# Part buffer 0 of the expert stage and the halves of tokens and results exchange their places in SBUF

## The chip, the cores and the metric

One core of one Trainium2 chip runs the kernel. The metric is the device time of one execution in microseconds (us), as the median of several runs. The engines are TensorE (PE; its weight loads are shown as PEld), VectorE (DVE), ScalarE (ACT), GpSimd (POOL) and SyncE (SP, which only issues the loads here).

## What is computed

Two layers of a diffusion backbone, for 128 context tokens and 128 latent tokens with 1024 channels in float32. Each layer has a mixer and a channel mixer. The channel mixer is a dense SwiGLU in layer 0, and in layer 1, where the change lies, a choice of 2 of 8 experts:

```python
def _swiglu(h, wg, wu, wd):
    return (jax.nn.silu(h @ wg) * (h @ wu)) @ wd

# D_MODEL = 1024, FF_EXPERT = 3584, N_EXPERTS = 8, 256 tokens
gates = jnp.sum(jax.nn.one_hot(top_i, N_EXPERTS) * top_w[..., None], axis=1)
for e in range(N_EXPERTS):
    y = y + gates[:, e:e + 1] * _swiglu(t, wg[e], wu[e], wd[e])
```

## The kernel before

**Stages.** The mixer of layer 0 comes first, then its dense SwiGLU (some 370 to 570 us), the mixer of layer 1, and from about 910 us to the end a loop over the eight experts. For each expert the kernel gathers its tokens (at most 128 of the 256) with a matmul, multiplies them with all its weights, and adds the result back to the tokens with another matmul, the scatter.

**Split operands.** A float32 operand is taken as a high half in the format float32r plus the rest, the low half. A product is three matmuls in float32r: high x high, high x low and low x high (L853, L854 and L855 in `split_mm`). The tokens are the stationary operand (128 x 128, loaded into the array), the weights are the moving one (128 x 512, streamed).

**Weights on their way.** SyncE loads 1 MB pieces into slots 0, 1 and 2 of the tensor `ring` (a slot is 4096 float32 a partition). ScalarE copies a *part*, half a slot, to its high half (L1411, `expert_high`), VectorE subtracts to make its low half (L2275, `expert_low`), and TensorE multiplies. The halves of part j go to part buffer j % 3, which `e_part` hands out to all three engines. An expert has 42 parts (EQ), each used by 12 matmuls: j = 0 to 27 are gate and up, 28 to 41 are down. Since 42 is a multiple of 3, part j has the same buffer in all experts.

**Places.** SBUF tensors are laid out in the order in which they are declared: `ring` first (slots 0 to 3), then `x`, `hT`, the constants `cst` and smaller ones, and `arena` last. `STr`, the matrix of the scatter, lies in `hT`. The names `ring_r` and `arena_r` are slot 3 and the front of the arena seen as float32r. Slot 3 takes loads in the earlier stages, but none in the loop over experts: there it is part buffer 0, the high half in its first 2048 elements and the low half in the next. Part buffers 1 and 2 are `arena_r[:, 0:8192]`. Further in the arena lie the halves of the gathered tokens (`hg_hi`, `hg_lo`, at 8192), of the activated product (`eT_hi`, `eT_lo`, at 10240), which the down stage has as stationary operand, and of the down product (`yd_hi`, `yd_lo`, at 20992), which the scatter has as moving operand (L1252, L1253).

**What an expert is on TensorE.** Gate/up and down parts in a row. Behind the second part stands the scatter of the expert before, with a few small matmuls (`ST`, L1298 and L1301). Behind each further fourth gate/up part (j = 5, 9, ... 25), and once more in the down stage ahead of j = 32, stand four transposes of activated tokens (`turn`, L1269), and ahead of j = 34 the gather of the next expert's tokens (L1241). So seven gate/up parts and two down parts come behind something other than a part.

**Order.** Every engine's order is written out by hand and waits are on semaphores with fixed counts. `part_lo` lets TensorE start a part and SyncE reload a slot, `part_used` and `bank_full` let ScalarE write a part buffer again. The dense stage works alike with parts of half the size (12 matmuls each as well, six for either group of tokens): two of its four part buffers lie in slot 3, two at the front of the arena.

Of the kernel before, what the change touches and what calls it, by code (L numbers as in the profile page):

```python
# [32 lines left out]
D = 1024  # L33
# [297 lines left out]
EHALF = W // 2  # L331
# [18 lines left out]
def build(nc, a, outs):  # L350

    y_prompt, y_sample, new_k, new_v, new_state = outs
    with ExitStack() as ctx:
# [73 lines left out]

        ring_r = nc.alloc_sbuf_tensor_at("ring_r", [P, W], F32R, offset=nc.lookup_mloc(ring).addr + 4 * 3 * W)
        arena_r = nc.alloc_sbuf_tensor_at("arena_r", [P, 23040], F32R, offset=nc.lookup_mloc(arena).addr)
        hg_hi, hg_lo = arena_r[:, 8192:9216], arena_r[:, 9216:10240]  # L430
        yd_hi, yd_lo = arena_r[:, 20992:22016], arena_r[:, 22016:23040]
        STr = nc.alloc_sbuf_tensor_at("STr", [P, G * P], F32R, offset=nc.lookup_mloc(hT).addr + 4 * 1536)
        eT_hi, eT_lo = arena_r[:, 10240:13824], arena_r[:, 13824:17408]

# [22 lines left out]
        def e_part(j):  # L457

            s = j % EPARTS
            b = ring_r[:, 0:2 * EHALF] if s == 0 else arena_r[:, (s - 1) * 2 * EHALF:s * 2 * EHALF]  # L460
            return b[:, 0:EHALF], b[:, EHALF:2 * EHALF]

        ps = ctx.enter_context(nc.psum_tensor("ps", [P, NB, 512], F32))
# [294 lines left out]
        def _(pe):  # L758
# [502 lines left out]
            def experts(p):  # L1261
                with pe.Fori(0, EXPERTS) as e:
# [9 lines left out]
                    for i in range(EC):  # L1272
                        gu = [(e_claim(p, E, "G", i), 0), (e_claim(p, E, "U", i), 512)]
                        for q in range(4):
                            j = 4 * i + q
                            if i == 0 and q % 2 == 0:
                                e_await_copied(pe, p, E, "hg", q // 2, back=1)
                            pe.wait_ge(part_lo, E * EQ + (PART_BASE + j + 1))
                            w_hi, w_lo = e_part(j)
                            for c in range(2):  # L1280
                                k = 2 * q + c
                                ks = slice(k * P, (k + 1) * P)
                                inss = split_mm([(o_, slice(D * c + n, D * c + n + 512)) for o_, n in gu], hg_hi[:, ks], hg_lo[:, ks],
                                                w_hi, w_lo, k == 0, k == KD - 1)
                            if q < 3:
                                inss[1].then_inc(part_used, 1)
                            if q == 1 and i:
                                turn(i - 1)
                            elif q == 1:
                                for n in range(2):  # L1290
                                    e_await_copied(pe, p, E, "D", n, back=1)
                                for g in range(G):
                                    for n in range(2):
                                        ins = scatter(g, n)
                                ins.then_inc(scattered, 1)
                                o_ = e_claim(p, E, "ST")
                                for g in range(G):
                                    mm(o_[:, 256:257], S[:, g * P:(g + 1) * P], wsel[:, g:g + 1], start=(g == 0),  # L1298
                                       stop=(g == G - 1), skip_group_check=True)
                                for g in range(G):  # L1300
                                    ins = tr(o_[:, g * P:(g + 1) * P], S[:, g * P:(g + 1) * P], ident)  # L1301
                                e_full(ins, "ST")
                        e_full(inss[0], "G", i), e_full(inss[1], "U", i)
                    ds = [(e_claim(p, E, "D", 0), slice(0, 512)), (e_claim(p, E, "D", 1), slice(512, 1024))]
                    for i in range(EC):
                        if i == TAIL:
                            turn(EC - 1)
                        if i == GATHER:
                            pe.wait_ge(sel_ready, E + 2)
                            for h in range(2):  # L1310
                                gather(h, e_claim(p, E, "hg", h))
                        e_await_copied(pe, p, E, "T", i)
                        for q in range(2):
                            j = 2 * EUIDX["d", i] + q
                            pe.wait_ge(part_lo, E * EQ + (PART_BASE + j + 1))
                            w_hi, w_lo = e_part(j)
                            for c in range(2):
                                f = 4 * i + 2 * q + c
                                fs, cs = slice(f * P, (f + 1) * P), slice(c * D, (c + 1) * D)
                                inss = split_mm(ds, eT_hi[:, fs], eT_lo[:, fs], w_hi[:, cs], w_lo[:, cs], f == 0, f == 4 * EC - 1)  # L1320
                            if j < EQ - 1:
                                inss[1].then_inc(part_used, 1)
# [26 lines left out]
        def _(sc):  # L1349
# [56 lines left out]
            def expert_high(p, E, j):  # L1406
                s_ = (j // 2) % XRING
                if j % 2 == 0:
                    sc.wait_ge(w_loaded[s_], E * (32 * EUPER[s_]) + (16 * UBASE[s_] + 32 * (j // 2 // XRING + 1)))
                await_part_free(sc, p, E, j)  # L1410
                act_(e_part(j)[0], raw_part(j), ACT.Copy).then_inc(part_hi, 1)  # L1411
# [961 lines left out]
```

## Time and profile before

| | us |
|---|---|
| median of 3 runs | 1942.04 |
| lowest, highest | 1940.99, 1943.09 |
| profiled execution | 1941.47 |
| its span in the trace | 1939.2 |

| engine | busy in the span, us | share |
|---|---|---|
| TensorE | 1871.1 | 96% |
| VectorE | 1401.3 | 72% |
| ScalarE | 1089.8 | 56% |
| GpSimd | 29.9 | 2% |

The span is the traced part of the profiled execution; 2.3 us lie around it. A matmul counts as busy from its start to the end of its results, so matmuls overlap: one lasts some 390 ns, the next starts some 230 ns after it. How fast TensorE goes is therefore read from the distances between starts, in the timeline. The timeline joins equal neighbours into one row ("x2"), whose start is that of the first.

### The profile page before, as it was taken

To read this page: it belongs to the slowest core of one execution; us is meant where nothing else is said; L and a number is where in the kernel's file an instruction comes from. 1 tells how busy PE (TensorE), PEld (TensorE's weight loads), DVE (VectorE), ACT (ScalarE), POOL (GpSimd) and SP (SyncE) were. 2 spreads that over 40 slices of the span, in tenths; PEclk is the share of its full clock that TensorE was granted. 3 is DMA by queue.
4 is the path that set the end of the run, shared out by engine and by line. 5 is a ranking of instruction groups with operands and counts; after the bars stand their busy time and mean duration, and the time that the engine had idled before them with its cause. 6 is when DMAs were issued, how large, how long until landed. Compare 5 with 4: busy or idle time off the path is not lost.

```text
span 1939.2 us, 24178 instructions
## 1 busy us (share of the span) xinstructions
PE 1871.1 (96%) x9097; PEld 1406.5 (73%) x9097; DVE 1401.3 (72%) x1420; ACT 1089.8 (56%) x1031; POOL 29.9 (2%) x53
## 2 busy tenths in 40 slices
PE   4999999999989999998999999999999999999995
PEld 1885554677868855546888888888888888888884
DVE  1575853644566677536988888879889798898886
ACT  2453332444444433325777777777677776777773
POOL 1000010000000000100000000000000000000000
PEclk9999999999989999999999999999999999999998
DMA  9766444576565653525999999999999999999992
GB/s 352 261 214 211 151 149 161 199 260 217 196 217 211 234 180 132 179 87 205 355 369 325 369 342 352 365 327 366 338 354 368 339 354 345 349 367 344 349 366 108
DMA packets 231135, 531.71 MB, mean 274 GB/s; under 512 B 7832, under 2 KB 10448, under 8 KB 231072
## 3 DMA queue, kind: packets, MB, share of 16 engines
q1 hardware_dynamic: 227024, 520.78, 74.2%
q0 software_dynamic: 3168, 9.80, 1.6%
q8 instruction: 42, 0.69, 0.1%
q10 hardware_dynamic: 880, 0.27, 0.1%
q14 instruction: 21, 0.17, 0.0%
HBM read 528.20 MB, written 2.62 MB: 274 GB/s over the span
## 4 chain that ended last, share of the span: by engine, by line
PE 95%; DVE 2%; issue 1%; DMA 1%; ACT 0%; ACTq 0%; POOL 0%; DVEq 0%; POOLq 0%
PE ps L853 20%; PE ps L854 20%; PE ps L855 20%; PE ps L783 16%; PE ps L840 2%; PE ps L817 2%; PE ps L804 2%; PE ps L806 2%; PE ps L807 2%; PE ps L1241 2%; PE ps L1269 1%; DMA arena<-in_cv_w 1%; PE ps L1109 1%; PE ps L962 0%; PE ps L993 0%
## 5 line engine op out<-in xcount | busy, mean ns | idle before, releaser
L2275 DVE TENSOR_TENSOR arena_r<-ring,arena_r 128x2048 fp32r<-128x2048 f32 x224 | 512.4, 2292 | 96.8 <-ACT arena_r L1411 95.2
L1411 ACT ACTIVATE arena_r<-ring 128x2048 fp32r<-128x2048 f32 x225 | 431.1, 1916 | 84.3 <-PE ps L855 84.3
L853 PE MATMUL ps<-arena_r 128*128 128x512 f32 x1128 | 446.7, 396 | 8.2 <-DVE arena_r L1775 6.4
L854 PE MATMUL ps<-arena_r 128*128 128x512 f32 x1128 | 441.1, 391 | 0.0
L855 PE MATMUL ps<-arena_r 128*128 128x512 f32 x1128 | 364.1, 390 | 0.0
L2275 DVE TENSOR_TENSOR ring_r<-ring,ring_r 128x2048 fp32r<-128x2048 f32 x113 | 259.0, 2292 | 42.3 <-ACT ring_r L1411 40.2
L853 PEld LDWEIGHTS ps<-arena_r 128*128 128x128 f32 x1128 | 213.1, 189 | 55.4 <-issue 8.3
L855 PEld LDWEIGHTS ps<-arena_r 128*128 128x128 f32 x1128 | 212.8, 189 | 45.3
L854 PEld LDWEIGHTS ps<-arena_r 128*128 128x128 f32 x1128 | 213.0, 189 | 44.0
L1411 ACT ACTIVATE ring_r<-ring 128x2048 fp32r<-128x2048 f32 x113 | 216.5, 1916 | 45.1 <-PE ps L855 45.1
L853 PE MATMUL ps<-ring_r,arena_r 128*128 128x512 f32 (+1 forms) x592 | 235.4, 398 | 2.4 <-DVE arena_r L2270 1.7
L854 PE MATMUL ps<-ring_r,arena_r 128*128 128x512 f32 (+1 forms) x592 | 231.9, 392 | 0.0
L783 PE MATMUL ps<-ring,hT 128*128 128x512 f32 x512 | 226.1, 596 | 0.2
L855 PE MATMUL ps<-ring_r,arena_r 128*128 128x512 f32 (+1 forms) x592 | 193.0, 394 | 0.0
L783 PEld LDWEIGHTS ps<-ring,hT 128*128 128x128 f32 x512 | 95.0, 190 | 117.5 <-issue 117.4
L1775 DVE TENSOR_TENSOR arena_r<-ring,arena_r 128x1024 fp32r<-128x1024 f32 (+1 forms) x98 | 116.9, 1202 | 84.2 <-ACT arena_r L1397 83.4
L1397 ACT ACTIVATE arena_r<-ring 128x1024 fp32r<-128x1024 f32 (+1 forms) x98 | 101.2, 1041 | 131.4 <-PE ps L855 86.4
L1356 ACT ACTIVATE arena<-ps 128x512 f32<-128x512 f32 (+1 forms) x122 | 68.0, 594 | 180.8 <-PE ps L783 97.5
L853 PEld LDWEIGHTS ps<-ring_r,arena_r 128*128 128x128 f32 x592 | 111.5, 188 | 32.3 <-issue 7.0
L855 PEld LDWEIGHTS ps<-ring_r,arena_r 128*128 128x128 f32 x592 | 111.2, 188 | 26.4
L854 PEld LDWEIGHTS ps<-ring_r,arena_r 128*128 128x128 f32 x592 | 111.3, 188 | 24.5 <-issue 0.2
L1660 ACT ACTIVATE arena_r<-ps 128x512 fp32r<-128x512 f32 x92 | 54.0, 597 | 82.5 <-PE ps L1269 71.9
(238 smaller groups left out, 1905.3 us busy)
## 6 DMA issues: line engine op xcount, KB each, us to landing
ring<-in_moe_w_gate SPq DMA_DIRECT2D x113, 1024.0 KB, 5.1
ring<-in_moe_w_up SPq DMA_DIRECT2D x113, 1024.0 KB, 7.4
ring<-in_moe_w_down SPq DMA_DIRECT2D x112, 1024.0 KB, 6.4
ring<-in_w_in SPq DMA_DIRECT2D x28, 2048.0 KB, 8.2
ring<-in_w_mod SPq DMA_DIRECT2D x24, 2048.0 KB, 8.8
ring<-in_ffd_w_gate SPq DMA_DIRECT2D x5, 2048.0 KB, 13.3
ring<-in_ffd_w_up SPq DMA_DIRECT2D x5, 2048.0 KB, 7.8
ring<-in_ffd_w_down SPq DMA_DIRECT2D x5, 2048.0 KB, 7.7
```

What stands on the lines that cost most here:

```text
L783: ins = mm(o_[:, 0:n], lhs(k), w[:, k, n0:n0 + n], start=(k == 0), stop=(k == ks - 1))
L804: mm(o_, w_hi[:, ws], h_hi[:, ks], start=(k == 0 and c % 2 == 0), stop=False, skip_group_check=True)
L806: mm(o_, w_hi[:, ws], hm_lo[:, ks], start=False, stop=False, skip_group_check=True)
L853: mm(o_, hi, w_hi[:, n], start=start, stop=False)
L854: mm(o_, hi, w_lo[:, n], start=False, stop=False)
L855: return [mm(o_, lo, w_hi[:, n], start=False, stop=stop) for o_, n in pairs]
L1356: free(act_(out, bank(name) if src is None else src, func, **kw), *name)
L1397: act_(early_part(j)[0][:, 0:n], slot(SLOT[UIDX[name]])[:, first_:first_ + n], ACT.Copy).then_inc(part_hi, 1)
L1411: act_(e_part(j)[0], raw_part(j), ACT.Copy).then_inc(part_hi, 1)
L1660: act_(out, ebank(name), ACT.Copy).then_inc(act_hi, 1)
L1775: V.tensor_tensor(w_lo[:, 0:n], slot(SLOT[UIDX[name]])[:, first_:first_ + n], w_hi[:, 0:n].bitcast(F32), ALU.subtract).then_inc(part_lo, 1)
L2275: V.tensor_tensor(w_lo, raw_part(j), w_hi.bitcast(F32), ALU.subtract).then_inc(part_lo, 1)
```

## The change

Part buffer 0 leaves slot 3. Its high half goes to the arena at 8192, its low half to the arena at 20992, each 2048 elements, where the halves of the gathered tokens and of the down product were. Those four blocks of 1024 elements go to slot 3. All sizes, instructions, their order and their waits stay.

```diff
-        hg_hi, hg_lo = arena_r[:, 8192:9216], arena_r[:, 9216:10240]
-        yd_hi, yd_lo = arena_r[:, 20992:22016], arena_r[:, 22016:23040]
+        hg_hi, hg_lo, yd_hi, yd_lo = (ring_r[:, i * D:(i + 1) * D] for i in range(4))
...
         def e_part(j):
 
             s = j % EPARTS
-            b = ring_r[:, 0:2 * EHALF] if s == 0 else arena_r[:, (s - 1) * 2 * EHALF:s * 2 * EHALF]
+            if s == 0:
+                return arena_r[:, 8192:8192 + EHALF], arena_r[:, 20992:20992 + EHALF]
+            b = arena_r[:, (s - 1) * 2 * EHALF:s * 2 * EHALF]
             return b[:, 0:EHALF], b[:, EHALF:2 * EHALF]
```

The built programs show which tensors each instruction names: behind `<-` stand the operands of a matmul, and one name alone means that both lie in that tensor. Lines behind the edit are one higher in the changed kernel. TensorE in the gate/up stage, the end of a part of buffer 0 and the start of the next part, which is in buffer 1; before:

```order
2560 L853 MATMUL ps<-ring_r,arena_r 128x512
2561 L854 MATMUL ps<-ring_r,arena_r 128x512
2562 L853 MATMUL ps<-ring_r,arena_r 128x512
2563 L854 MATMUL ps<-ring_r,arena_r 128x512
2564 L855 MATMUL ps<-ring_r,arena_r 128x512 x2
2565 L1278 REGISTER_ALU
2566 L853 MATMUL ps<-arena_r 128x512
2567 L854 MATMUL ps<-arena_r 128x512
```

and in the changed kernel:

```order
2560 L854 MATMUL ps<-arena_r,ring_r 128x512
2561 L855 MATMUL ps<-arena_r,ring_r 128x512
2562 L854 MATMUL ps<-arena_r,ring_r 128x512
2563 L855 MATMUL ps<-arena_r,ring_r 128x512
2564 L856 MATMUL ps<-arena_r,ring_r 128x512 x2
2565 L1279 REGISTER_ALU
2566 L854 MATMUL ps<-arena_r,ring_r 128x512
2567 L855 MATMUL ps<-arena_r,ring_r 128x512
```

The moving weights of buffer 0 are in the arena now, and the stationary tokens of all gate/up parts are in slot 3. TensorE in the down stage, the last matmuls of part j=33 (buffer 0) and the gather behind it; before:

```order
2667 L854 MATMUL ps<-ring_r,arena_r 128x512
2668 L853 MATMUL ps<-ring_r,arena_r 128x512
2669 L854 MATMUL ps<-ring_r,arena_r 128x512
2670 L855 MATMUL ps<-ring_r,arena_r 128x512 x2
2671 L1309 REGISTER_ALU
2672 L1241 MATMUL ps<-hT,arena 128x128 x8
```

and in the changed kernel:

```order
2667 L855 MATMUL ps<-arena_r 128x512
2668 L854 MATMUL ps<-arena_r 128x512
2669 L855 MATMUL ps<-arena_r 128x512
2670 L856 MATMUL ps<-arena_r 128x512 x2
2671 L1310 REGISTER_ALU
2672 L1242 MATMUL ps<-hT,arena 128x128 x8
```

In the down stage both operands of every part lie in the arena now.

## Rows read from the trace of the kernel before

**Rows 1.** The page: the slices' GB/s, and the chain that ended last by engine.
```profile
GB/s 352 261 214 211 151 149 161 199 260 217 196 217 211 234 180 132 179 87 205 355 369 325 369 342 352 365 327 366 338 354 368 339 354 345 349 367 344 349 366 108
...
PE 95%; DVE 2%; issue 1%; DMA 1%; ACT 0%; ACTq 0%; POOL 0%; DVEq 0%; POOLq 0%
```
**Rows 2.** Busy us of each engine in a stretch: PE, PEld, DVE, ACT, POOL, clock, DMA, GB/s.
```profile
1200.00:1400.00 200.00, 200.00 (x930) 164.74 (x929) 171.74 (x101) 145.57 (x99) 0.00 (x0) 1.00 0.96 349
```
**Rows 3.** Groups from 900 us on: busy us, mean ns | idle before, its releaser.
```profile
L2275 DVE TENSOR_TENSOR arena_r<-ring,arena_r 128x2048 fp32r<-128x2048 f32 x224 | 512.4, 2292 | 96.8 <-ACT arena_r L1411 95.2 <-issue 0.4
L1411 ACT ACTIVATE arena_r<-ring 128x2048 fp32r<-128x2048 f32 x225 | 431.1, 1916 | 84.3 <-PE ps L855 84.3
...
L854 PE MATMUL ps<-arena_r 128*128 128x512 f32 x896 | 350.5, 391 | 0.0
...
L2275 DVE TENSOR_TENSOR ring_r<-ring,ring_r 128x2048 fp32r<-128x2048 f32 x113 | 259.0, 2292 | 42.3 <-ACT ring_r L1411 40.2
...
L1411 ACT ACTIVATE ring_r<-ring 128x2048 fp32r<-128x2048 f32 x113 | 216.5, 1916 | 45.1 <-PE ps L855 45.1
...
L854 PE MATMUL ps<-ring_r,arena_r 128*128 128x512 f32 x448 | 176.9, 395 | 0.0
...
L1253 PE MATMUL ps<-arena_r,STr 128*128 128x512 f32 x36 | 14.3, 396 | 0.0
```
**Rows 4.** Timeline of TensorE, second expert, j=1 to j=4: start us, us, instruction.
```profile
1041.07 0.39 PE L1252 MATMUL ps<-arena_r,STr 128*128 128x512 f32 x1
...
1041.53 0.40 PE L1252 MATMUL ps<-arena_r,STr 128*128 128x512 f32 x1
1041.77 0.40 PE L1253 MATMUL ps<-arena_r,STr 128*128 128x512 f32 x1
...
1042.93 0.50 PE L1298 MATMUL ps<-hT 128*128 128x1 f32 x4
...
1043.47 0.48 PE L853 MATMUL ps<-arena_r 128*128 128x512 f32 x1
...
1046.32 0.40 PE L853 MATMUL ps<-ring_r,arena_r 128*128 128x512 f32 x1
...
1049.14 0.40 PE L853 MATMUL ps<-arena_r 128*128 128x512 f32 x1
...
1051.90 0.39 PE L853 MATMUL ps<-arena_r 128*128 128x512 f32 x1
```
**Rows 5.** Timeline of TensorE, same expert: starts of j=6, 7, 8, 9, 10, 11.
```profile
1054.98 0.48 PE L853 MATMUL ps<-ring_r,arena_r 128*128 128x512 f32 x1
...
1057.86 0.39 PE L853 MATMUL ps<-arena_r 128*128 128x512 f32 x1
...
1060.61 0.39 PE L853 MATMUL ps<-arena_r 128*128 128x512 f32 x1
...
1063.33 0.40 PE L853 MATMUL ps<-ring_r,arena_r 128*128 128x512 f32 x1
...
1066.49 0.48 PE L853 MATMUL ps<-arena_r 128*128 128x512 f32 x1
...
1069.35 0.39 PE L853 MATMUL ps<-arena_r 128*128 128x512 f32 x1
```
**Rows 6.** Timeline of TensorE, third expert: start and end of its scatter.
```profile
1166.42 0.39 PE L1252 MATMUL ps<-arena_r,STr 128*128 128x512 f32 x1
...
1168.29 0.50 PE L1298 MATMUL ps<-hT 128*128 128x1 f32 x4
```
**Rows 7.** Timeline of TensorE, dense stage: slot 3 from 398.53, arena from 404.15.
```profile
398.53 0.40 PE L853 MATMUL ps<-ring_r,arena_r 128*128 128x512 f32 x1
...
401.35 0.39 PE L853 MATMUL ps<-ring_r,arena_r 128*128 128x512 f32 x1
...
404.15 0.40 PE L853 MATMUL ps<-arena_r 128*128 128x512 f32 x1
...
409.63 1.47 PE L817 MATMUL ps<-cst,arena 128*128 128x128 f32 x12
```

## The prediction

> **What bounds the kernel now.** Start with the chain of work that ended last: 95% of the span is TensorE [rows 1]. Then the engine table of a stretch in the expert loop: TensorE is busy 200.00 of 200 us at the full granted clock (1.00, the 2.4 GHz level), VectorE 171.74, ScalarE 145.57, and the DMA engines move 349 GB/s [rows 2]. The groups of instructions of that loop say who waits for whom: ScalarE's splits are idle 84.3 and 45.1 us, ended by TensorE's L855, and VectorE's wait for ScalarE [rows 3]. Nobody holds TensorE up. So in this loop time is the number of matmuls times the distance from one start to the next, and only what alters that distance alters the time, one for one.
>
> The change touches no count, no order and no wait; it moves operands. So the question is whether the distance depends on where they lie, and the starts in the timeline answer that. Twelve matmuls make one part. Part j=8 has weights and tokens in the arena: 1060.61 to 1063.33, 2.72 us, 0.2267 us each [rows 5]. Part j=3 streams its weights from the ring's slot 3, its tokens lie in the arena: 1046.32 to 1049.14, 2.82 us, 0.235 each [rows 4]. The part behind it, all arena again, takes 2.76 us (1049.14 to 1051.90) [rows 4]: leaving the slow pairing costs another 0.04. The dense stage, with other loads, another order and parts half as long, says the same: 24 matmuls from slot 3 take 5.62 us (398.53 to 404.15), their last 12 take 2.80 (from 401.35), the 24 from the arena behind them 5.48 (404.15 to 409.63), which is 24 x 0.2267 plus 0.04 [rows 7]. The same sits in the mean durations: L854 takes 391 ns in the arena and 395 with slot 3 [rows 3].
>
> **Which operand does it?** After the change the gate/up matmuls stream from the arena and have their tokens, the stationary operand, in slot 3: the pairing turned round. Only one place of this trace has the stationary operand outside the arena while the moving one is inside, in this number format: the scatter of results, L1252 and L1253, with STr in hT. Its eight matmuls take 1.86 us (1041.07 to 1042.93) and in the next expert 1.87 (1166.42 to 1168.29): 0.2325 to 0.2338 each, not 0.2267 [rows 4, 6], and L1253 lasts 396 ns [rows 3]. The first two already take 0.46 (to 1041.53 [rows 4]) behind an arena part, so they have not inherited it. I read from this: it is slow when one operand is in the arena and the other in the tensors ahead of it, whichever is which.
>
> The Trainium skill, "SBUF — State Buffer", section "Who interferes with whom", says that TensorE never waits for another user of SBUF; taken as the whole story on where a TensorE operand lies, it would make this change worth 0 us. Rows 4 and 7 show a price of place all the same, 2.82 against 2.72 us a part; whether that is a wait on somebody no row shows.
>
> **The change part by part, for one expert.** There are 42 parts, j = 0 to 41; buffer 0 has j = 0, 3, ... 39. The first 28 are gate/up, the last 14 down.
> Besides the steady prices, I need that of a part right behind a turn, the scatter or the gather, where TensorE changes to short matmuls and back. Slot 3 behind a turn: 1054.98 to 1057.86, 2.88 us. Arena behind a turn: 1066.49 to 1069.35, 2.86 [rows 5]; behind the scatter: 1043.47 to 1046.32, 2.85 [rows 4]. I use 2.88 and 2.85.
> - Gate/up before. Buffer 0 has 10 parts, 8 x 2.82 + 2 x 2.88 = 28.32. Buffer 1 has 9, 7 x 2.76 + 2 x 2.85 = 25.02. Buffer 2 has 9, 6 x 2.72 + 3 x 2.85 = 24.87. Together 78.21 us.
> - Gate/up after: all 28 parts are of the mixed pairing. The price of a steady part is bounded by 2.72 (the stationary place costs nothing) and 12 x 0.24 = 2.88 (the longest distance in the scatter, 1041.53 to 1041.77 [rows 4]). I take 12 x 0.2338 = 2.805, from the scatter, the row that has this pairing [rows 6]; the dense stage's settled 2.80 and the loop's 2.82 lie around it. Seven parts stand behind a turn or the scatter, and there the mixed pairing paid 0.06 more than its steady 2.82, or 0.08 more than 2.80, so 2.885: 21 x 2.805 + 7 x 2.885 + 0.02 for coming in = 79.12 us. **+0.91 us.**
> - Down before: 4 x 2.82, then 4 x 2.76 + 2.85, then 4 x 2.72 + 2.85 = 38.90 us. After, eT and all three buffers are in the arena: 12 x 2.72 + 2 x 2.85 + 0.04 for leaving the mixed stage = 38.38. **-0.52 us.**
> - Scatter: yd goes to slot 3 and STr stays in hT, both outside the arena. No row shows that pairing; between 8 x 0.2267 = 1.81 and 1.87. I take the pure price, **-0.05 us**, and its whole range is 0.4 us in eight experts.
> - ScalarE and VectorE write part 0 into the arena instead of the slot: 1916 ns and 2292 ns in both places [rows 3], so 0. Their writes of hg and yd into slot 3 are eight short ones an expert, off the critical path with 54 us of ScalarE and 28 us of VectorE idle in 200 [rows 2]. The loads go where they went, and no queue is passed by anything.
> - Turns, gather, the dense stage and both mixers keep their places: 0.
>
> Sum: 0.91 - 0.52 - 0.05 = +0.34 us an expert, **+2.7 us** in eight. The profiled run took 1941.47 us (span 1939.2), so 1944.2; that run lies 0.57 below the median of the three, 1942.04. I say **1944.5**. What gate/up loses and what down wins nearly cancel: the slow pairing moves from 14 parts of 42 to 28, but two or three clean entries and exits go too. Steady prices of 2.80 and 2.82 give +2 and +6, that is 1943 to 1948: the likeliest case's own range.
>
> **Rivals.**
> 1. *The stationary place costs nothing*, and the scatter is slow for another reason (its accumulation over four banks). Gate/up then takes 21 x 2.72 + 7 x 2.85 = 77.07, -1.14 us; with the rest -1.71 an expert, **-13.7 us: 1928**. For it: all long slow stretches have the moving operand in the slot. Against it: the scatter [rows 4, 6]. The loads would have to come 1.4% faster than 349 GB/s [rows 2], which a slice of the page at 369 GB/s allows [rows 1]. 12%.
> 2. *It costs part of that*, some 0.231 a matmul: 336 x 8 x -0.0028 = -7.5, so **-5 us: 1937**. 10%.
> 3. *It costs more, and the kernel is slower.* The scatter changes its weights once in eight matmuls, gate/up every two or four. If the price comes with each fetch of weights from slot 3, a distance of 0.237 gives 28 x 0.039 = +1.09 more an expert, **+11 us: 1953**; at 0.24 it is +19. The time is over 0.2% slower from a distance of 0.2343 on, only 0.0005 above my value, so part of my own case falls here too. Against it: in the ring parts the moving operand changes with each matmul, and their distance is no larger than the scatter's. 12%.
> 4. *Place decides nothing*, the slow parts are slow by their turn in the rotation: no change, **1942**. The dense stage, with four buffers in rotation instead of three, speaks against it [rows 7]. The rule of the Trainium skill quoted above would end here too. 4%.
>
> The remaining 62% are my forecast. A change of 0.2% (3.9 us) is about what a measurement of this kernel can tell from none. Within it lie 47 of my 62, 4 of rival 4 and 3 of rival 2: **54%**. Slower: 15 of mine and 12 of rival 3: **27%**. Faster: rival 1 and most of rival 2: **19%**. The range 1937 to 1954 takes in my case, rival 4, nearly all of rival 3 and half of rival 2, and leaves out rival 1: 82%.
>
> **What will show it.** In the timeline of the loop, a gate/up part of buffers 1 and 2 must go from 2.72 to about 2.80 us, one of buffer 0 stay near 2.81, and all steady down parts be 2.72 (the first one 2.76). The scatter shows whether two operands outside the arena are fast together. In the mean durations, the group with tokens in slot 3 must be near 396 ns; at 391 rival 1 has it, above 400 rival 3. One expert should take 125.7 us from scatter to scatter, against 125.35 (1041.07 to 1166.42) [rows 4, 6]. Wrong altogether would be an idle TensorE in the loop, or splits of ScalarE or VectorE with other durations than 1916 and 2292 ns.

## The result

The changed kernel takes 1946.63 us (median of 12 runs, 1944.94 to 1947.75), the kernel before in the same runs 1942.03 (1940.24 to 1943.13). The ratio is 1.0025, with a 95% interval of 1.0017 to 1.0033: 4.6 us slower. The profiled execution's span is 1944.4 us, 5.2 more than before (one execution of each).

TensorE is still the bound. Two lines of the page of the changed kernel's profile show it: the first section (busy us, share, instructions) and the chain that ended last, against [rows 1].

```profile
PE 1874.3 (96%) x9097; PEld 1407.7 (72%) x9097; DVE 1402.0 (72%) x1420; ACT 1089.9 (56%) x1031; POOL 29.8 (2%) x53
...
PE 95%; DVE 2%; DMA 1%; SPq 1%; issue 1%; ACT 0%; POOL 0%; DVEq 0%; POOLq 0%; ACTq 0%
```

The same stretch of the expert loop as in [rows 2] (PE, PEld, DVE, ACT, POOL, clock, DMA, GB/s):

```profile
1200.00:1400.00 200.00, 200.00 (x926) 164.26 (x925) 171.74 (x101) 145.46 (x100) 0.00 (x0) 1.00 0.96 351
```

TensorE has no idle time in this stretch, at the full granted clock, and the stretch holds 926 matmul records in place of 930: each takes a little longer. Nothing else has become late. The groups of the changed kernel from 900 us on, against [rows 3] (busy us, mean ns, idle before):

```profile
L2276 DVE TENSOR_TENSOR arena_r<-ring,arena_r 128x2048 fp32r<-128x2048 f32 x337 | 770.3, 2292 | 142.7 <-ACT arena_r L1412 134.8 <-issue 0.4
L1412 ACT ACTIVATE arena_r<-ring 128x2048 fp32r<-128x2048 f32 x338 | 646.6, 1916 | 129.3 <-PE ps L856 129.3
...
L855 PE MATMUL ps<-arena_r,ring_r 128*128 128x512 f32 x896 | 355.0, 396 | 0.0
...
L855 PE MATMUL ps<-arena_r 128*128 128x512 f32 x448 | 174.5, 389 | 0.0
...
L1254 PE MATMUL ps<-ring_r,STr 128*128 128x512 f32 x36 | 14.1, 391 | 0.0
```

The splits of ScalarE and VectorE keep 1916 and 2292 ns and wait as before. The gate/up matmuls, with their tokens in slot 3, are at 396 ns now, the down matmuls at 389, and the scatter, both of whose operands lie outside the arena now, fell from 396 to 391. The distances between starts say the same. Here is TensorE's timeline in the second expert: the scatter from 1042.44 to 1044.27, then the starts of parts j = 2, 3, 4, 5, against [rows 4]:

```profile
1042.44 0.39 PE L1253 MATMUL ps<-ring_r,STr 128*128 128x512 f32 x1
...
1044.27 0.50 PE L1299 MATMUL ps<-hT 128*128 128x1 f32 x4
...
1044.80 0.48 PE L854 MATMUL ps<-arena_r,ring_r 128*128 128x512 f32 x1
...
1047.69 0.40 PE L854 MATMUL ps<-arena_r,ring_r 128*128 128x512 f32 x1
...
1050.50 0.39 PE L854 MATMUL ps<-arena_r,ring_r 128*128 128x512 f32 x1
...
1053.31 0.40 PE L854 MATMUL ps<-arena_r,ring_r 128*128 128x512 f32 x1
```

Part 3 (buffer 0) and part 4 (buffer 1) both take 2.81 us, and part 2, behind the scatter, 2.89. Over the whole loop the steady gate/up parts, those that come right behind another part, have a mean of 2.811 to 2.812 us in each of the three buffers. Two parts of the down stage, the second of them behind a turn, take 2.72 (1128.75 to 1131.47) and 2.83 us (1131.83 to 1134.66):

```profile
1128.75 0.39 PE L854 MATMUL ps<-arena_r 128*128 128x512 f32 x1
...
1131.47 0.60 PE L1270 MATMUL ps<-cst,arena 128*128 128x128 f32 x4
...
1131.83 0.48 PE L854 MATMUL ps<-arena_r 128*128 128x512 f32 x1
...
1134.66 0.39 PE L854 MATMUL ps<-arena_r 128*128 128x512 f32 x1
```

And the next scatter, for the length of one expert:

```profile
1168.35 0.39 PE L1253 MATMUL ps<-ring_r,STr 128*128 128x512 f32 x1
```

An expert takes 125.91 us from scatter to scatter, against 125.35 before [rows 4, 6]: +0.56 us, 4.5 us in eight experts, which is the result of 4.6 within its uncertainty.

### The profile page after: what moved, and what is told of

The parts are those of the page before. It is cut to its first block, busy times and chain, and to the rows that moved or that the text cites. A ratio compares the mean times of both kernels' runs of the same rounds, so it can differ in the third digit from the quotient of the medians.

```text
span 1944.4 us, 24178 instructions
## 1 busy us (share of the span) xinstructions
PE 1874.3 (96%) x9097; PEld 1407.7 (72%) x9097; DVE 1402.0 (72%) x1420; ACT 1089.9 (56%) x1031; POOL 29.8 (2%) x53
## 4 chain that ended last, share of the span: by engine, by line
PE 95%; DVE 2%; DMA 1%; SPq 1%; issue 1%; ACT 0%; POOL 0%; DVEq 0%; POOLq 0%; ACTq 0%
PE ps L854 20%; PE ps L855 20%; PE ps L856 20%; PE ps L784 16%; PE ps L841 2%; PE ps L805 2%; PE ps L807 2%; PE ps L808 2%; PE ps L818 2%; PE ps L1242 2%; PE ps L1270 1%; DMA ring<-in_w_mod 1%; PE ps L1110 1%; PE ps L963 0%; PE ps L994 0%
## 5 line engine op out<-in xcount | busy, mean ns | idle before, releaser
L2276 DVE TENSOR_TENSOR arena_r<-ring,arena_r 128x2048 fp32r<-128x2048 f32 x337 | 770.3, 2292 | 142.7 <-ACT arena_r L1412 134.8
L1412 ACT ACTIVATE arena_r<-ring 128x2048 fp32r<-128x2048 f32 x338 | 646.6, 1916 | 129.3 <-PE ps L856 129.3
L854 PE MATMUL ps<-arena_r,ring_r 128*128 128x512 f32 x896 | 359.8, 402 | 1.7 <-DVE ring_r L2271 1.7
L855 PE MATMUL ps<-arena_r,ring_r 128*128 128x512 f32 x896 | 355.0, 396 | 0.0
L856 PE MATMUL ps<-arena_r,ring_r 128*128 128x512 f32 x896 | 282.5, 396 | 0.0
L854 PE MATMUL ps<-arena_r 128*128 128x512 f32 (+1 forms) x680 | 267.9, 394 | 8.2 <-DVE arena_r L1776 6.4
L855 PE MATMUL ps<-arena_r 128*128 128x512 f32 (+1 forms) x680 | 265.3, 390 | 0.0
L856 PE MATMUL ps<-arena_r 128*128 128x512 f32 (+1 forms) x680 | 225.4, 390 | 0.0
L856 PEld LDWEIGHTS ps<-arena_r,ring_r 128*128 128x128 f32 x896 | 168.8, 188 | 40.9
L854 PEld LDWEIGHTS ps<-arena_r,ring_r 128*128 128x128 f32 x896 | 168.8, 188 | 40.2 <-issue 1.9
L855 PEld LDWEIGHTS ps<-arena_r,ring_r 128*128 128x128 f32 x896 | 168.9, 188 | 38.5
L854 PEld LDWEIGHTS ps<-arena_r 128*128 128x128 f32 x680 | 129.1, 190 | 37.1 <-issue 8.3
L856 PEld LDWEIGHTS ps<-arena_r 128*128 128x128 f32 x680 | 128.9, 190 | 26.9
L855 PEld LDWEIGHTS ps<-arena_r 128*128 128x128 f32 x680 | 129.2, 190 | 25.9
L1880 DVE SCALAR_TENSOR_TENSOR arena<-z,vecs,arena 128x256 f32<-128x256 f32 x240 | 98.1, 479 | 0.4
L805 PE MATMUL ps<-arena_r 128*128 128x256 f32 x320 | 91.1, 285 | 0.0
L807 PE MATMUL ps<-arena_r 128*128 128x256 f32 x320 | 90.5, 283 | 0.0
```

The costliest lines, as they stand in the source:

```text
L805: mm(o_, w_hi[:, ws], h_hi[:, ks], start=(k == 0 and c % 2 == 0), stop=False, skip_group_check=True)
L807: mm(o_, w_hi[:, ws], hm_lo[:, ks], start=False, stop=False, skip_group_check=True)
L854: mm(o_, hi, w_hi[:, n], start=start, stop=False)
L855: mm(o_, hi, w_lo[:, n], start=False, stop=False)
L856: return [mm(o_, lo, w_hi[:, n], start=False, stop=stop) for o_, n in pairs]
L1880: ins = V.scalar_tensor_tensor(out=a4[:, c], in0=src, scalar=w, in1=a4[:, c], op0=ALU.mult, op1=ALU.add)
```

## The experiments: what makes a pairing slow

The prediction priced the pairing "one operand in the arena, the other ahead of it" and left open why it is slow. After the result there were three theories:

- Theory 1: a matmul is fast only when the start addresses of its moving and its stationary operand agree modulo 64 bytes, that is, when their distance is a multiple of 64.
- Theory 2: the tensor, or how far apart the two lie, decides.
- Theory 3: as theory 1, but modulo 128.

Addresses are bytes within a partition. In the built kernel before, the arena starts 54,944 bytes behind slot 3, which is 214 x 256 + 160, and `STr` starts 30,720 bytes behind slot 3, a multiple of 256. All float32r operands start at a multiple of 512 bytes (128 elements) within their tensors, so only the starts of the tensors (the bases) alter a distance modulo 512 or less. Most experiments move a base with a small unused tensor. No experiment alters an instruction or its order; only addresses differ.

### 32 and 64 bytes of gap, and a shifted slot

```diff
         flag = ctx.enter_context(nc.sbuf_tensor("flag", [P, 1], I32))
 
+        sb("spacer", 8)
         arena = sb("arena", 27136)
```

> The kernel before with an unused tensor of 8 float32 (32 bytes a partition) declared ahead of the arena. Only the addresses in the arena move, by 32 bytes; the whole computation stays. In the kernel before the arena's operands start 32 bytes past a multiple of 64, those of slot 3 and hT at a multiple of 64. Theory 1 (a float32r matmul is slow when the start addresses of its moving and its stationary operand differ modulo 64 bytes): every pairing now agrees, all parts take 2.72 us and the scatter 1.81. In the expert loop 42 parts lose what they had above that, 1.71 us an expert, 13.7 us; in the dense stage 35 parts in slot 3 lose 0.08 us each and 17 exits 0.04, 3.5 us. Together -17 us, 1925 us. Theory 2 (slow when one operand lies in the arena and the other in the tensors ahead of it, wherever exactly): no change, 1942. Theory 3 (as 1, but modulo 128 bytes): the arena is 64 bytes off instead of 32, so still slow, 1942.

Measured: 1935.97 us (1934.62 to 1937.66), ratio to the kernel before 0.9971 (0.9961 to 0.9981; all ratios of this part are to that kernel). Part 3, from slot 3, takes 2.77 us where it took 2.82:

```profile
1043.59 0.40 PE L854 MATMUL ps<-ring_r,arena_r 128*128 128x512 f32 x1
...
1046.36 0.40 PE L854 MATMUL ps<-arena_r 128*128 128x512 f32 x1
```

> The changed kernel with the same unused 8 float32 ahead of the arena. Theory 1 (addresses modulo 64 bytes): all gate/up parts go from 2.81 to 2.72 us, and this kernel and the one before with the gap come to the same time, 1925 us, 21 us under the changed kernel: with equal alignment it doesn't matter which tensor lies where. Theory 2 (tensor or distance): 1946.6, as the changed kernel. Theory 3 (modulo 128): 1946.6.

Measured: 1943.36 us (1941.77 to 1944.11), ratio 1.0008 (0.9998 to 1.0017). Gate/up parts take 2.80 us. Against the kernel before with the same gap of 8, the change costs 7.4 us here, not 4.6.

The third run shifts the view of slot 3 in the changed kernel:

```diff
-        ring = sb("ring", RING * W)
+        ring = sb("ring", RING * W + 16)
...
-offset=nc.lookup_mloc(ring).addr + 4 * 3 * W)
+offset=nc.lookup_mloc(ring).addr + 4 * (3 * W + 8))
```

> The changed kernel, where not the arena but the float32r view of slot 3 (dense part buffers 0 and 1, gathered tokens, down product) starts 8 float32 later; the ring is 16 float32 longer, so everything behind it keeps its address modulo 64. Slot 3 and the arena are then both 32 bytes past a multiple of 64, and also of 128. Theories 1 and 3: gate/up parts at 2.72 us, the dense stage 3.5 us faster; only the scatter pairs slot 3 (32 past) with STr (0 past) and is slow again, 1.87 for 1.81 us, 0.4 us in all: 1925.5 us. Theory 2: 1946.6 us.

Measured: 1942.93 us (1941.52 to 1944.39), ratio 1.0007 (0.9997 to 1.0016). My text overlooked that the 16 float32 added to the ring move the arena by 64 bytes too. The distance is then 54,944 + 64 - 32 = 54,976 bytes, exactly that of the run before it, though both bases are other ones. Modulo 128 the two do not agree, so this was not the fast case of theory 3 that the text expected. Instead the run compares two kernels with one distance and different addresses: parts 3 and 4, first with the gap of 8, then with the shifted slot, are equal at 2.80 us.

```profile
1046.47 0.39 PE L855 MATMUL ps<-arena_r,ring_r 128*128 128x512 f32 x1
...
1049.27 0.39 PE L855 MATMUL ps<-arena_r,ring_r 128*128 128x512 f32 x1
...
1052.07 0.39 PE L855 MATMUL ps<-arena_r,ring_r 128*128 128x512 f32 x1
```

```profile
1045.78 0.40 PE L854 MATMUL ps<-arena_r,ring_r 128*128 128x512 f32 x1
...
1048.58 0.40 PE L854 MATMUL ps<-arena_r,ring_r 128*128 128x512 f32 x1
...
1051.38 0.40 PE L854 MATMUL ps<-arena_r,ring_r 128*128 128x512 f32 x1
```

The control has `sb("spacer", 16)` in the kernel before:

> Control: the kernel before with 16 unused float32 (64 bytes) ahead of the arena. Addresses move, but their remainder modulo 64 stays 32. Theories 1, 2 and 3 all say no change: 1942 us, parts of buffer 0 at 2.82 us. If it is faster, what counts is a larger unit or the mere gap, and theory 1 is wrong in its number.

Measured: 1939.73 us (1938.27 to 1940.31), ratio 0.9988 (0.9978 to 0.9998), with part 3 at 2.81 us:

```profile
1046.98 0.40 PE L854 MATMUL ps<-ring_r,arena_r 128*128 128x512 f32 x1
...
1049.79 0.40 PE L854 MATMUL ps<-arena_r 128*128 128x512 f32 x1
```

All three theories missed: theory 1 needed 17 us from a gap of 8 and nothing from 16, theories 2 and 3 nothing from either, and the gap of 8 gave 6 us. The 2 us at a gap of 16 would be weak evidence by themselves, since the interval ends at 0.9998. The mean of the loop's steady parts in slot 3 bears them out: 2.803 us against 2.814 in the kernel before. What is left is a dependence on the distance modulo something larger than 64, since equal distances gave equal times. The next texts call this theory 4 (the distance modulo 512 bytes decides), and keep as theory 2b that the tensors have a share and the low address bits only alter it.

### Distance 0 and 256

To bring the distance to a multiple of 512, `condT` (192 bytes) moves from behind slot 3 to ahead of the ring, and the gap of 8 stays:

```diff
+        condT = sb("condT", 48)
         ring = sb("ring", RING * W)
...
-        condT = sb("condT", 48)
...
+        sb("spacer", 8)
         arena = sb("arena", 27136)
```

> The kernel before, with condT (192 bytes a partition) declared ahead of the ring and 8 unused float32 ahead of the arena. Nothing is left out. The runs so far killed the theories modulo 64 and the pure tensor theory; what they leave is the distance between the start of the moving and the start of the stationary operand modulo 512 bytes (theory 4). All pairs inside the arena are at 0 and take 0.2267 us a matmul; slot 3 against the arena was 160 in the kernel before, 192 with the gap of 8, 224 with 16. Here it is 0 for slot 3, hT and the arena alike. Theory 4: all pairings at 0.2267, expert loop -13.7 us, dense stage -3.5 us: 1925 us (1923 to 1927). Theory 2b (the tensors ahead of the arena are slow against the arena, and the low address bits only alter by how much): still above 0.2267 in slot 3, 1935 to 1942 us.

Measured: 1926.05 us (1924.55 to 1926.27), ratio 0.9917 (0.9900 to 0.9933). Part 3 from slot 3 takes 2.72 us, as inside the arena:

```profile
1042.67 0.39 PE L854 MATMUL ps<-ring_r,arena_r 128*128 128x512 f32 x1
...
1045.39 0.39 PE L854 MATMUL ps<-arena_r 128*128 128x512 f32 x1
```

> The changed kernel with the same two moves, so slot 3, hT and the arena are at distance 0 modulo 512. Nothing is left out. Theory 4: all gate/up parts from 2.81 to 2.72 us and the same time as the kernel before with these moves, 1925 us: then the change itself costs nothing and the 4.6 us are the price of the distance. Theory 2b: gate/up parts stay above 2.76 us, 1940 to 1947 us.

Measured: 1925.83 us (1925.16 to 1926.26), ratio 0.9919 (0.9903 to 0.9936). The scatter takes 1.81 us (1036.40 to 1038.21), part 3 takes 2.72:

```profile
1036.40 0.39 PE L1254 MATMUL ps<-ring_r,STr 128*128 128x512 f32 x1
...
1038.21 0.50 PE L1300 MATMUL ps<-hT 128*128 128x1 f32 x4
...
1042.94 0.39 PE L855 MATMUL ps<-arena_r,ring_r 128*128 128x512 f32 x1
...
1045.66 0.39 PE L855 MATMUL ps<-arena_r,ring_r 128*128 128x512 f32 x1
```

With the distance at 0 modulo 512, the change costs nothing: 1925.83 against 1926.05, and one expert takes 123.68 us in both, from scatter to scatter (mean of six). What the change cost was the distance, and how many matmuls have it.

The kernel before with `sb("spacer", 24)` and nothing else:

> The kernel before with 24 unused float32 ahead of the arena: slot 3 against the arena at distance 256 bytes modulo 512, which is 0 modulo 256 and modulo 128. If the unit is 128 or 256 bytes: 1925 us and slot 3 parts at 2.72. If it is 512 or more (theory 4 as stated): slot 3 parts stay at 2.75 to 2.82, 1934 to 1942 us. Theory 2b: the same 1934 to 1942.

Measured: 1924.35 us (1923.18 to 1926.01), ratio 0.9914 (0.9897 to 0.9930). Part 3 from slot 3 and part 4 from the arena both take 2.72 us:

```profile
1039.58 0.39 PE L854 MATMUL ps<-ring_r,arena_r 128*128 128x512 f32 x1
...
1042.30 0.39 PE L854 MATMUL ps<-arena_r 128*128 128x512 f32 x1
...
1045.02 0.39 PE L854 MATMUL ps<-arena_r 128*128 128x512 f32 x1
```

So distances count at most modulo 256 bytes. An expert takes 123.68 us here too. This kernel is 17.5 us under the one before, by 96 unused bytes.

### The tensor has no share

Here no operand changes its tensor. Inside the arena the halves of tokens, activated product and down product, and what lies behind them, start 32 bytes later, and the part buffers stay (the arena grows by the same 8 elements, which is left out here).

```diff
-        hg_hi, hg_lo = arena_r[:, 8192:9216], arena_r[:, 9216:10240]
-        yd_hi, yd_lo = arena_r[:, 20992:22016], arena_r[:, 22016:23040]
+        hg_hi, hg_lo = arena_r[:, 8200:9224], arena_r[:, 9224:10248]
+        yd_hi, yd_lo = arena_r[:, 21000:22024], arena_r[:, 22024:23048]
...
-        eT_hi, eT_lo = arena_r[:, 10240:13824], arena_r[:, 13824:17408]
+        eT_hi, eT_lo = arena_r[:, 10248:13832], arena_r[:, 13832:17416]
...
-        at[0] = 17408
+        at[0] = 17416
```

> The kernel before, in which nothing leaves its tensor: inside the arena the halves of tokens (hg), of activated product (eT) and of the down product (yd), with htok, sil, act, ln2 and gbc2 behind them, start 8 float32 (32 bytes) later, the part buffers stay. Nothing is left out. Stationary and moving operand of the parts of buffers 1 and 2 are then both in the arena and 32 bytes apart modulo 512. Theory 4: these 28 parts an expert go from 2.72 to 2.77 to 2.81 us; buffer 0's get the distance that the gap of 8 gave them and fall from 2.82 to some 2.76; the 12 exits at 0.04 vanish: +0.4 to +1.2 us an expert, 1945 to 1952 us. Theory 2b (what counts is which tensor): buffers 1 and 2 stay at 2.72 us, 1936 to 1942 us.

Measured: 1950.27 us (1949.48 to 1950.51), ratio 1.0043 (1.0027 to 1.0060). Part 8, all in the arena, takes 2.80 us (1063.06 to 1065.86), where it took 2.72 [rows 5]; theory 2b is refuted:

```profile
1063.06 0.40 PE L853 MATMUL ps<-arena_r 128*128 128x512 f32 x1
...
1065.86 0.39 PE L853 MATMUL ps<-ring_r,arena_r 128*128 128x512 f32 x1
```

The same distance, 32 bytes, between slot 3 and the arena, by `condT` ahead of the ring and `sb("spacer", 16)`:

> The kernel before with condT ahead of the ring and 16 unused float32 ahead of the arena: slot 3 and the arena at distance 32 bytes. The parts of buffers 1 and 2 of the run with the inner shift had that distance with both operands in the arena and took 0.2335 us a matmul. If only the distance counts, not the tensors, buffer 0 has the same here: 12 x 0.2335 = 2.80 us a part, with the exits of 0.04 1940 to 1942 us. If the place in the tensors has a share too: another price, below 2.76 or above 2.84 us.

Measured: 1938.95 us (1937.47 to 1940.69), ratio 0.9986 (0.9976 to 0.9995), a little under the range. Part 3 takes 2.80 us, the price of the shift inside the arena. Part 4 behind it takes 2.74, not the 2.76 that the text had counted with (leaving the slow stretch costs 0.02 and not 0.04). With some 12 such parts in each of eight experts, this is an estimated 1.5 to 2 us, and would account for the whole coming out under the range:

```profile
1047.68 0.40 PE L854 MATMUL ps<-ring_r,arena_r 128*128 128x512 f32 x1
...
1050.48 0.39 PE L854 MATMUL ps<-arena_r 128*128 128x512 f32 x1
...
1053.22 0.39 PE L854 MATMUL ps<-arena_r 128*128 128x512 f32 x1
```

And distance 128, by `condT` ahead of the ring and `sb("spacer", 40)`:

> The kernel before with condT ahead of the ring and 40 unused float32 ahead of the arena: slot 3 and hT are at distance 128 bytes from the arena modulo 512. Distances 0 and 256 are known as fast (1926, 1924 us), 160, 192, 224 as slow. If the unit is 128 bytes: parts of buffer 0 at 2.72 us, 1925 us. If it is 256: 2.75 to 2.82 us, 1934 to 1942.

Measured: 1937.96 us (1936.54 to 1940.72), ratio 0.9981 (0.9972 to 0.9991). Part 3 takes 2.79 us, so distances count modulo 256 bytes, not 128:

```profile
1048.82 0.40 PE L854 MATMUL ps<-ring_r,arena_r 128*128 128x512 f32 x1
...
1051.61 0.39 PE L854 MATMUL ps<-arena_r 128*128 128x512 f32 x1
```

Put together, here is the price of a part of 12 matmuls by the distance from the moving to the stationary operand, modulo 256 bytes. Where slot 3 streams to tokens in the arena the kernel before has 160; turned round, the changed one has 256 - 160 = 96. The figures are means over the loop's steady gate/up parts with that distance; a single part as read from rows of 0.01 us can lie 0.01 to either side.

| distance, bytes | us a part | where |
|---|---|---|
| 0 | 2.72 | inside the arena; slot 3 with 0 or 256 |
| 32 | 2.80 | inside the arena, and slot 3 |
| 64 | 2.80 | changed kernel, gap of 8; shifted slot |
| 96 | 2.81 | changed kernel |
| 128 | 2.79 | kernel before, distance 128 |
| 160 | 2.81 | kernel before |
| 192 | 2.77 | kernel before, gap of 8 |
| 224 | 2.80 | kernel before, gap of 16 |

The price is not quite a function of the distance alone. In the run with the shift inside the arena the parts of buffer 0 were at 192, between parts at 32. Some of them took 2.75 us (j = 9, 12, 21) and others 2.80 (j = 3, 15, 27), the same ones in each expert, where the gap of 8 gave 2.76 or 2.77 to all of them. So something beside the distance has a share; which part stood before is likely, and not shown.

### Each half of the change alone

Results only: the low half of buffer 0 and yd exchange places, the tokens stay.

```diff
-        yd_hi, yd_lo = arena_r[:, 20992:22016], arena_r[:, 22016:23040]
+        yd_hi, yd_lo = ring_r[:, 2 * D:3 * D], ring_r[:, 3 * D:4 * D]
...
+            if s == 0:
+                return ring_r[:, 0:EHALF], arena_r[:, 20992:20992 + EHALF]
```

> One half of the change alone: the low half of part buffer 0 goes to the arena at 20992 and the down product's halves (yd) to the second half of slot 3; the high half of buffer 0 stays in the slot and the tokens (hg) stay in the arena. Nothing is left out. Theory 4 with a price for each matmul by its own pair: in the 14 parts of buffer 0 the 4 of 12 matmuls that stream the low half are at distance 0 now, 14 x 4 x 0.0077 = -0.43 us an expert, the scatter -0.05: -3.8 us, 1938 us, so this half is a gain. If instead a mixed stretch is slow as a whole, whichever its pairs: 1941 to 1942 us.

Measured: 1937.70 us (1936.20 to 1938.66), ratio 0.9980 (0.9970 to 0.9989). Part 3, eight of whose matmuls have the slow distance and four the fast one, takes 2.79 us; the mean of such parts is 2.785, which is 2.72 plus two thirds of the 0.094 that twelve slow pairs cost. In the groups between 930 and 1900 us, L856, which streams the low half, is at 391 ns over all three buffers, as it was for the arena alone in [rows 3], where slot 3 had 395. L855, which streams the high half from the slot, is still at 399. So the price goes by the number of slow pairs and not by the stretch; from start to start the steps within such a part differ by several ns either way, so what a single matmul pays isn't shown.

```profile
1045.39 0.40 PE L855 MATMUL ps<-ring_r,arena_r 128*128 128x512 f32 x1
...
1048.18 0.39 PE L855 MATMUL ps<-arena_r 128*128 128x512 f32 x1
```

```profile
L856 PE MATMUL ps<-arena_r 128*128 128x512 f32 x1307 | 510.7, 391 | 0.0
...
L855 PE MATMUL ps<-ring_r,arena_r 128*128 128x512 f32 x435 | 173.4, 399 | 0.0
```

Tokens only: the high half of buffer 0 and hg exchange places.

```diff
-        hg_hi, hg_lo = arena_r[:, 8192:9216], arena_r[:, 9216:10240]
+        hg_hi, hg_lo = ring_r[:, 0:D], ring_r[:, D:2 * D]
...
+            if s == 0:
+                return arena_r[:, 8192:8192 + EHALF], ring_r[:, EHALF:2 * EHALF]
```

> The other half alone: the high half of part buffer 0 goes to the arena at 8192 and the tokens' halves (hg) to the first half of slot 3; the low half of buffer 0 stays in the slot, yd in the arena. Nothing is left out. Price by pair: the 18 gate/up parts of buffers 1 and 2 +1.10 us an expert as in the changed kernel; the 10 of buffer 0 have 8 mixed matmuls and 4 in which both operands lie in the slot, -0.34; down parts of buffer 0 8 matmuls at distance 0, -0.25: +0.51 us an expert, +4.1 us, 1946 us. Slow as a whole: buffer 0 gains nothing, +9 us, 1951.

Measured: 1946.56 us (1945.92 to 1949.00), ratio 1.0026 (1.0016 to 1.0036). So one half of the change wins 4 us and the other loses 4.9. They do not add up to the whole's 4.6, and should not: in either half alone buffer 0's low half meets the gate/up tokens in its own tensor (both in the arena, or both in the slot), in the whole change it does not. That is 40 matmuls an expert at 0.0077 us, 2.5 us in eight, saved twice and then lost: -4.0 + 4.9 + 2 x 2.5 = 5.9, against 4.6 measured. The scatter-to-scatter times, which are far steadier than the medians, show that the difference is real: 124.83, 126.07 and 125.91 us against 125.36, so the halves and the correction give +0.80 us an expert and the whole +0.55. The count of pairs leaves out the parts at and behind a change of distance: in the tokens-only run steady down parts of buffers 0 and 1 take 2.775 and 2.755 us, 0.02 more than the count gives and 0.03 for leaving the slow pairs, while in the whole change all but the first of them are at 2.72.

## Why the prediction was right, and where not

Forecast 1944.5 and slower by 2.5 us in the median, measured 1946.63 and 4.6, inside the range of 1937 to 1954 and of the likeliest case's own 1943 to 1948. "Within 0.2%" had the highest chance; the measured 0.25% lies just beyond it, where I had put 27%, and its interval (0.17 to 0.33%) takes in both. The prediction had said that its own case crosses 0.2% from 0.2343 us between two starts on; the measured mean is 0.2342 to 0.2343.

- **TensorE's distance from start to start is the only thing that counts**: right. No idle time in the stretch, no other duration changed.
- **The mixed pairing costs the same turned round**: right here. It was taken from eight scatter matmuls, and all 336 gate/up matmuls of an expert followed it. Rival 1 (stationary place free, 2.72 us a part), rival 2 (0.231 us a matmul, 2.77 a part) and rival 4 (place decides nothing) are refuted by parts 3 and 4 at 2.81 us, and so is rival 3 (2.84 and more).
- **Why it held is partly luck.** The scatter streams from the arena to `STr`, which is the distance 96 bytes, the very one that gate/up got by the change. So the row that I took the price from had the right distance, for a reason I did not know. That both directions cost the same holds for 160 and 96 (2.81 and 2.81 us); with a gap of 8 they are 192 and 64 and cost 2.77 and 2.80, and the same change loses 7.4 us; with the even distance it loses nothing.
- **Parts behind a turn or the scatter**: 2.885 forecast, 2.88 to 2.89 measured.
- **Down**: steady parts at 2.72 as forecast; the one behind a turn 2.83 where I put 2.85.
- **Scatter**: both operands outside the arena were fast (391 ns, 1.83 us) as I took it, not the mixed 1.87. In the changed kernel it comes behind a mixed stretch and pays for leaving it; with the even distance it is 1.81.
- **The sum**: +0.34 us an expert forecast, +0.55 measured. Summed from the starts (mean of the second to seventh expert), gate/up went from 78.15 to 79.24 us, +1.09 where I had +0.91; down from 38.84 to 38.34, -0.50 where I had -0.52; the scatter lost 0.04 where I had 0.05. So the gap lies in gate/up. The sum after was 0.12 too low, nearly all of it the steady price, 2.811 to 2.812 us and not 2.805, in 21 parts. The sum before was 0.06 too high, because I read the parts in slot 3 as 2.82 us from rounded starts, and their mean is 2.814. The mechanism as priced was right; its net is a small difference of large terms, and the sum carried a digit less than it needed.
- **The general rule that I read from the trace was wrong in kind**: "slow when one operand is in the arena and the other in the tensors ahead of it". The tensor plays no part, as the shift inside the arena (2.80 us) and the even distance with slot 3 (2.72) show. It forecast this change rightly because slot 3 and `STr` are a multiple of 256 bytes apart, so every pair across the arena's start had a slow distance and every other pair the fast one.
- **The rule of the Trainium skill** ("SBUF — State Buffer", "Who interferes with whom") that TensorE never waits for another user of SBUF, taken as the whole story, would have given no change. The runs don't contradict it, since no other engine's work was altered between 2.72 and 2.80 us a part; they show that it is not the whole story.

## What to carry to other kernels

When one engine has no idle time, read the distance from start to start of its instructions, by operand and place: a difference of 3% that follows a tensor's name is a price that a move of buffers can carry along. The name may only stand for an address, though. Before moving large buffers to repair it, shift the bases by a few bytes with an unused tensor and measure; here 96 bytes gave 17.5 us, and exchanging 16 KB a partition each way lost 4.6. And where a forecast is the small net of a large gain and a large loss, get the price per instruction to one digit more than the rows have, by dividing long stretches.

## What the runs showed of the hardware

For back-to-back float32r matmuls of 128 x 512 with a new weight load each, at the full granted clock, the distance between starts was 0.2267 us when the start addresses of the moving and the stationary operand in a partition were equal modulo 256 bytes, and 0.229 to 0.235 us at every other distance tried (32 to 224 bytes, in steps of 32). Neither the absolute addresses (two kernels with other bases and the same distance: 2.80 us a part and 125.66 and 125.68 us an expert) nor the tensor mattered.

The first part behind a slow stretch pays more, once: 0.02 to 0.03 us after a distance of 32 or 128 bytes, 0.04 after 160 or 224, 0.05 after 192.

Why the hardware does so stays open. The runs show that the distance in bytes is what alters the time, not which part of TensorE's reading it hinders, and not why 192 bytes is cheaper (2.77) than 160 (2.81). Nor do they tell a matmul's own stationary operand from that of the next one, since neighbours in a part have theirs in the same tensor; in the trace of the kernel before, a weight load (0.19 us) starts with the matmul ahead of its own (at 1061.07, behind the start of L853 at 1061.06). Other shapes of float32r matmul and distances that are no multiple of 32 bytes were not tried.
